# Down product of an MLP turned: hidden activations as the stationary operand, 512 weight columns as the moving one, closing norm along the free axis

**Trace summary.** How to read it: one execution, slowest core, us unless ns; L and a number is a source line. 1 busy time by engine, 2 the same in 40 slices (tenths; PEclk the granted TensorE clock), 3 DMA queues, 4 the chain that set the end, 5 groups by cost and what they waited for, 6 DMA issues and landing times.

```text
span 2660.4 us, 57120 instructions
## 1 busy us (share of the span) xinstructions
PE 2580.0 (97%) x23854; PEld 2499.3 (94%) x23854; DVE 1020.3 (38%) x1377; ACT 1224.2 (46%) x1508; POOL 1895.4 (71%) x786
## 2 busy tenths in 40 slices
PE   6999999998999999999999999999899999999997
PEld 5999999898999999999898989999899999999997
DVE  3444455316666340315444453323481130220322
ACT  3454444555666554535344443445443343443443
POOL 3766677676666787756475756788688888888885
PEclk8999999999999999989999999999999999999998
DMA  4554455454444466545353545466465666666664
GB/s 169 153 157 143 143 156 154 135 175 128 143 143 139 149 189 207 154 122 162 105 165 114 158 121 151 139 189 212 147 186 174 184 183 189 184 187 185 183 188 136
DMA packets 120072, 425.62 MB, mean 160 GB/s; under 512 B 12720, under 2 KB 18992, under 8 KB 119600
## 3 DMA queue, kind: packets, MB, share of 16 engines
q1 hardware_dynamic: 115152, 416.55, 51.9%
q10 hardware_dynamic: 4704, 5.77, 0.7%
HBM read 418.07 MB, written 4.19 MB: 159 GB/s over the span
## 4 chain that ended last, share of the span: by engine, by line
PE 92%; DVE 4%; ACT 2%; issue 1%; DMA 0%; ACTq 0%; SPq 0%; DVEq 0%
PE ps L218 20%; PE ps L220 20%; PE ps L227 19%; PE ps L291 15%; PE ps L1833 3%; PE ps L282 3%; PE ps L278 2%; PE ps L277 2%; PE ps L1126 2%; ACT wh L199 1%; PE ps L809 1%; DVE hl L323 1%; PE ps L1725 1%; PE ps L1727 1%; PE ps L1733 1%
## 5 line engine op out<-in xcount | busy, mean ns | idle before, releaser
L2788 POOL TENSOR_TENSOR wl<-raw,wh 128x1024 fp32r<-128x1024 f32 x782 | 1895.2, 2445 | 743.4 <-ACT wh L199 742.7
L199 ACT ACTIVATE wh<-raw 128x2048 fp32r<-128x2048 f32 x391 | 748.1, 1913 | 635.1 <-PE ps L227 374.4
L218 PE MATMUL ps<-hh,wh 128*128 128x256 f32 (+1 forms) x3120 | 777.5, 287 | 18.9 <-DVE hl L323 15.9
L220 PE MATMUL ps<-hl,wh 128*128 128x256 f32 (+1 forms) x3120 | 774.0, 287 | 0.0
L218 PEld LDWEIGHTS ps<-hh,wh 128*128 128x128 f32 x3120 | 595.1, 191 | 25.2 <-issue 12.5
L220 PEld LDWEIGHTS ps<-hl,wh 128*128 128x128 f32 x3120 | 596.6, 191 | 0.0
L227 PE MATMUL ps<-hh,wl 128*128 128x256 f32 (+1 forms) x3120 | 406.9, 283 | 0.0
L227 PEld LDWEIGHTS ps<-hh,wl 128*128 128x128 f32 x3120 | 388.6, 188 | 0.0
L218 PE MATMUL ps<-gh,wh 128*128 128x256 f32 x1264 | 303.2, 281 | 0.0
L220 PE MATMUL ps<-gl,wh 128*128 128x256 f32 x1264 | 302.9, 281 | 0.0
L218 PEld LDWEIGHTS ps<-gh,wh 128*128 128x128 f32 x1264 | 238.2, 188 | 0.6 <-issue 0.6
(11 more groups left out here) (415 smaller groups left out, 3019.3 us busy)
## 6 DMA issues: line engine op xcount, KB each, us to landing
raw<-weights SPq DMA_DIRECT2D x782, 512.0 KB, 3.5
xT<-tokens SPq DMA_DIRECT2D x1, 2176.0 KB, 8.7
spill<-xT ACTq DMA_DIRECT2D x1, 2048.0 KB, 14.2
xT<-spill ACTq DMA_DIRECT2D x1, 2048.0 KB, 8.9
out<-xT SPq DMA_DIRECT2D x4, 512.0 KB, 2.9
C<-consts SPq DMA_DIRECT2D x1, 2000.0 KB, 11.9
arena<-lora ACTq DMA_DIRECT2D x4, 384.0 KB, 3.2
P<-params SPq DMA_DIRECT2D x1, 125.0 KB, 12.8
```

The source lines that it names most:

```text
L199: nc.scalar.activation(wh[:, m % 2, :, :].rearrange("p a b -> p (a b)"), raw[:, 2 * (m % 2):2 * (m % 2) + 2, :, :].rearrange("p a b c -> p ...
L218: nc.tensor.matmul(acc[0:m, 0:n], wh[:, slot, kt, 0:m], rh[:, kt, 0:n], start=(kt == kts[0]), stop=False)
L220: nc.tensor.matmul(acc[0:m, 0:n], wh[:, slot, kt, 0:m], rl[:, kt, 0:n], start=False, stop=False)
L2788: nc.gpsimd.tensor_tensor(wl[:, s // 2, h, :], raw[:, s, :, :], wh[:, s // 2, h, :].bitcast(F32), ALU.subtract)\
```

**Timings so far.**

| what | value |
|---|---|
| time, median of 3 runs | 2660.47 us (2654.58 to 2660.71) |
| span of the profiled execution | 2660.4 us |
| TensorE matmul busy | 2580.0 us, 97% of the span, 23,854 matmuls |
| TensorE weight load busy | 2499.3 us, 94% |
| GpSimd busy | 1895.4 us, 71% |
| ScalarE busy | 1224.2 us, 46% |
| VectorE busy | 1020.3 us, 38% |
| moved by DMA | 425.62 MB, 160 GB/s |
| chain that ended last | TensorE 92%, VectorE 4%, ScalarE 2% |

**Reference program.**

```python
D_MODEL, SEQ, D_FF = 2048, 256, 4 * 2048
def _rms_norm(x, gain):
    y = x * lax.rsqrt(jnp.mean(x * x, axis=-1, keepdims=True) + RMS_EPS)
    return y * gain
...
    hdn = jnp.square(jax.nn.relu(_rms_norm(x, norm_mlp_pre[l]) @ w_mlp_up[l]))
    x = x + _rms_norm(hdn @ w_mlp_down[l], norm_mlp_post[l])
```

**Patch.** The down product is turned. The stationary operand is now a 128 x 128 block of hidden activations (128 hidden features by 128 tokens), the moving operand is 512 columns of the down weights, and tokens come out on partitions. A weight tile covers 512 hidden features by 512 output features: 24 matmuls of 512 columns (4 blocks of hidden features x 2 blocks of tokens x 3 products) in place of 48 of 256. Four tiles in a row add into one pair of accumulator banks, so VectorE evicts 128 x 1024 once every four tiles. The host lays the down weights out accordingly, with the same number of tiles. x is turned to tokens on partitions by 32 transposes during the first down round, in groups of four, and copied out of the accumulators by VectorE. The gain of the closing norm comes as 128 equal rows (1 MB, one more load) and is multiplied in along the free axis during the last round; ScalarE squares with a row sum; the factor is a column, one number per token and half, used as a per-partition scalar. The output leaves as 128 x 2 x 2048.

```diff
@@ -226,6 +226,28 @@
                         pe.wait_ge(lo_done, 2 * q + kt // 8 + 1 + 2 * per * i)
                     ins = nc.tensor.matmul(acc[0:m, 0:n], wl[:, slot, kt, 0:m], rh[:, kt, 0:n],
                                            start=False, stop=(kt == kts[-1]))
+            return ins
+        def token_tile(pe, q, ahead, k, accs, rh, rl, late=()):
+            slot = q % 2
+            high, low = (x[:, slot, :, :].rearrange("p (k c) n -> p k (c n)", k=4) for x in (wh, wl))
+            for steps, count in late:
+                pe.wait_ge(steps.sem, count)
+            pe.wait_ge(hi_done, q + 1 + ahead)
+            for j in range(4):
+                for b, acc in enumerate(accs):
+                    tokens = slice(128 * b, 128 * b + 128)
+                    nc.tensor.matmul(acc, rh[:, 4 * k + j, tokens], high[:, j, :], start=(k == 0 and j == 0),
+                                     stop=False)
+                    nc.tensor.matmul(acc, rl[:, 4 * k + j, tokens], high[:, j, :], start=False, stop=False)
+            for j in range(4):
+                if j % 2 == 0:
+                    pe.wait_ge(lo_done, 2 * q + j // 2 + 1 + 2 * ahead)
+                for b, acc in enumerate(accs):
+                    tokens = slice(128 * b, 128 * b + 128)
+                    ins = nc.tensor.matmul(acc, rh[:, 4 * k + j, tokens], low[:, j, :], start=False,
+                                           stop=(k == 3 and j == 3))
             return ins
         ALL = range(KT)
@@ -2362,10 +2384,16 @@
                    t="sum all")
         SN2 = phase("hidden_norm", a="s0 s1 s2 s3", t="sum",
                     v="p0 h0 p1 h1 p2 h2 p3 h3 r1 r2 r3 f1 f2 mean square")
-        SO = phase("out_norm", a=" ".join(f"q{t} v{t}" for t in range(KT)) + " root", t="sum all",
-                   v=" ".join(f"s{t}" for t in range(1, KT)) + " var col p0 o0 p1 o1 p2 o2 p3 o3")
+        SO = phase("out_norm", a=" ".join(f"q{f}" for f in range(4)) + " root",
+                   v="g0 g1 g2 g3 all var col " + " ".join(f"o{f}" for f in range(4)))
+        SXT = phase("x_turned", t=" ".join(f"x{k}" for k in range(8)), v=" ".join(f"c{k}" for k in range(8)))
         fx = carve([("pair", PAIR), ("r", 4, 256), ("sq", 4, 256), ("mg", KT, 256), ("xg", KT, 256), ("sum", 256),
-                    ("both", KT), ("col", 2), ("mean", 2), ("square", 2)])
+                    ("both", KT), ("col", 2), ("mean", 2), ("square", 2), ("parts", 8)])
+        yt = og[:, :, :].rearrange("p a b -> p (a b)")[:, 0:4096].rearrange("p (b n) -> p b n", b=2)
+        xt = fx["xg"].rearrange("p a b -> p (a b)").rearrange("p (b n) -> p b n", b=2)
+        row = fx["mg"][:, 8:16, :].rearrange("p a b -> p (a b)")
+        yg = arena[:, PAIR:PAIR + 4096].rearrange("p (b n) -> p b n", b=2)
+        parts = fx["parts"].rearrange("p (b f) -> p b f", b=2)
         run, squares = fx["mg"][:, 0:4, :], (fx["mg"][:, 4:8, :], fx["mg"][:, 8:12, :])
         sums = ps[:, 6, 0:4].rearrange("p (a b) -> p a b", b=2)[:, :, 0]
         factor = ps[:, 7, 0:SEQ]
@@ -2514,11 +2542,22 @@
             rest(len(PIECES) - 1)
         SU = phase("mlp", a=" ".join(f"relu{t} hi{t}" for t in range(16)),
-                   v=" ".join(f"sq{t} lo{t}" for t in range(16)) + " " + " ".join(f"d{t}" for t in range(16)))
+                   v=" ".join(f"sq{t} lo{t}" for t in range(16)) + " d0 d1 d2 d3")
         fu = fx
         def mlp_pe(pe):
             A, V = SU["a"], SU["v"]
+            def turn_x(k):
+                b, f = k % 2, k // 2
+                if k < 2:
+                    pe.wait_ge(SN2["v"].sem, SN2["v"].at("h3"))
+                else:
+                    pe.wait_ge(SXT["v"].sem, SXT["v"].at(f"c{k - 2}"))
+                for j in range(4):
+                    ins = nc.tensor.transpose(ps[:, 4 + b, 128 * j:128 * j + 128],
+                                              xT[:, 4 * f + j, 128 * b:128 * b + 128], c("ident"))
+                ins.then_inc(SXT["t"].sem, SXT["t"].step(f"x{k}"))
             def body(i):
                 for t in range(2 if i == 0 else 0, 16):
@@ -2529,35 +2568,33 @@
                     if t >= 4:
                         pe.wait_ge(A.sem, A.at(f"relu{t - 4}", i))
                     elif ran(i - 1):
-                        pe.wait_ge(V.sem, V.at(f"d{t + 12}", i - 1))
+                        pe.wait_ge(V.sem, V.at(f"d{2 + t // 2}", i - 1))
                     tile(pe, "mlp", t, i, 32, [(ps[:, t % 4, :], hh, hl, ALL)], SEQ).then_inc(tile_done, 1)
-                pe.wait_ge(A.sem, A.at("hi11", i))
-                pe.wait_ge(V.sem, V.at("lo11", i))
-                for t in range(16):
-                    if t >= 4:
-                        pe.wait_ge(V.sem, V.at(f"d{t - 4}", i))
-                    tile(pe, "mlp", 16 + t, i, 32, [(ps[:, t % 4, :], gh, gl, ALL)], SEQ,
-                         late=() if t else ((A, A.at("hi15", i)), (V, V.at("lo15", i)))).then_inc(tile_done, 1)
+                for fb in range(4):
+                    accs = [ps[:, 2 * (fb % 2) + b, :] for b in range(2)]
+                    if fb >= 2:
+                        pe.wait_ge(V.sem, V.at(f"d{fb - 2}", i))
+                    for k in range(4):
+                        hidden = ((A, A.at(f"hi{4 * k + 3}", i)), (V, V.at(f"lo{4 * k + 3}", i)))
+                        token_tile(pe, FIRST["mlp"] + 16 + 4 * fb + k, 32 * i, k, accs, gh, gl,
+                                   late=hidden if fb == 0 else ()).then_inc(tile_done, 1)
+                        if i == 0 and k < 2:
+                            turn_x(2 * fb + k)
             mlp_opening(pe)
             for i in range(4):
                 body(i)
-            pe.wait_ge(SO["v"].sem, SO["v"].at(f"s{KT - 1}"))
-            column_sums(pe, fx["sum"], SO["t"])
-            pe.wait_ge(SO["v"].sem, SO["v"].at("col"))
-            spread_column(pe, fx["col"], SO["t"])
         def mlp_act(act):
             A, V = SU["a"], SU["v"]
-            def output(t):
-                Q, W = SO["a"], SO["v"]
-                act.wait_ge(V.sem, V.at(f"d{t}", 3))
-                if t >= 3:
-                    act.wait_ge(W.sem, W.at(f"s{t - 2}"))
-                nc.scalar.activation(ps[:, 5 + t % 2, 0:SEQ] if t else fx["sum"], og[:, t, 0:SEQ], ACT.Square)\
-                    .then_inc(Q.sem, Q.step(f"q{t}"))
-                nc.scalar.activation(fx["mg"][:, t, :], og[:, t, 0:SEQ], ACT.Copy, scale=p("mlp_post", t))\
-                    .then_inc(Q.sem, Q.step(f"v{t}"))
+            def output(f):
+                act.wait_ge(V.sem, V.at(f"d{f}", 3))
+                if f:
+                    act.wait_ge(SO["a"].sem, SO["a"].at(f"q{f - 1}"))
+                for b in range(2):
+                    ins = nc.scalar.activation(ps[:, 4 + b, :], yt[:, b, 512 * f:512 * f + 512], ACT.Square,
+                                               accum_out=parts[:, b, f:f + 1])
+                ins.then_inc(SO["a"].sem, SO["a"].step(f"q{f}"))
             def body(i):
                 if ran(i - 1):
@@ -2584,14 +2621,16 @@
                             act.wait_ge(SN2["v"].sem, SN2["v"].at("r1"))
                         nc.scalar.activation(squares[k % 2] if k else run, xT[:, 4 * k:4 * k + 4, 0:SEQ], ACT.Square)\
                             .then_inc(SN2["a"].sem, SN2["a"].step(f"s{k}"))
+                if i == 1:
+                    act.wait_ge(SN2["t"].sem, SN2["t"].at("sum"))
+                    act.dma_start(row, rows).then_inc(row_in, 16)
                 for t in range(14):
                     round_weights(act, "mlp", t + 18, i, 32)
-                    if i == 3:
-                        output(t)
+                    if i == 3 and t in (5, 9, 13):
+                        output((t - 5) // 4)
             for i in range(4):
                 body(i)
-            output(14)
-            output(15)
+            output(3)
             act.wait_ge(SO["v"].sem, SO["v"].at("var"))
             nc.scalar.activation(fx["col"], fx["col"], ACT.Sqrt)\
                 .then_inc(SO["a"].sem, SO["a"].step("root"))
@@ -2637,13 +2676,20 @@
                                                    op0=ALU.mult, op1=ALU.mult)\
                         .then_inc(N.sem, N.step("square"))
-            def output(t):
-                if t:
-                    dve.wait_ge(SO["a"].sem, SO["a"].at(f"q{t}"))
-                    if t > 1:
-                        dve.wait_ge(SO["v"].sem, SO["v"].at(f"s{t - 1}"))
-                    nc.vector.tensor_tensor(fx["sum"], fx["sum"], ps[:, 5 + t % 2, 0:SEQ], ALU.add)\
-                        .then_inc(SO["v"].sem, SO["v"].step(f"s{t}"))
+            def turned(k):
+                b, f = k % 2, k // 2
+                dve.wait_ge(SXT["t"].sem, SXT["t"].at(f"x{k}"))
+                nc.vector.tensor_copy(xt[:, b, 512 * f:512 * f + 512], ps[:, 4 + b, :])\
+                    .then_inc(SXT["v"].sem, SXT["v"].step(f"c{k}"))
+            def gained(f):
+                if f == 0:
```

(82 more changed lines are left out.)

**Estimate beforehand.** TensorE was taken as the bound, busy in every slice. From 2660.5 us, -18 for down tiles, +4 for transposes, +1 for the gain load and -4.5 for the tail gave 2643 us, range 2635 to 2654.

**After the run.** The edit hardly moved the run time (-0.24%).

The changed kernel takes 2654.28 us (median of 10 runs, 2650.75 to 2658.08) against 2660.6 us for the kernel before (median of 10, 2654.58 to 2665.9): ratio 0.9976, 95% interval 0.9966 to 0.9986. That is faster by 6.3 us; 17.6 were forecast.

A forecast was written before the change was run, and what follows sets the result against it.

The forecast's parts named there:

- the term of 12 ns for each matmul saved: Down tiles: about 12 ns of each matmul are fixed, so halving their number gives back 18 us over 64 tiles.
- strongest way to slower: Down product: fixed 12 ns scales with columns, gain products starve TensorE; near 2670 us; slower by over 0.3% given 0.05.
- matmuls of 272 columns: Check of the fixed 12 ns on the 272-column row: 125 ns against 113.3 + 12.
- The transposes: 32 transposes of x on top of the down product: 0.1 to 0.2 us each overlapped, +4 us.
- The load of the gain rows: The 1 MB load of gains may cost about 1 us of late weights.
- The tail: From last eviction to the end: 16.8 us becomes about 12.3, so -4.5 us.
- The feeders: Down tiles: feeders should keep up, GpSimd needing 4.8 us a tile, below the 5.41 of TensorE.
- The way to slower, gain products that block GpSimd for 6.9 us each: Gain products with SBUF operands, at 1.72 us per 256 columns, block GpSimd in three places and starve TensorE.
- the price of a 512-column matmul: Down tiles: a 512-column matmul estimated at 213.3 + 12 = 225 ns, a tile at 5.41 instead of 5.70 us.

**Why the gain was a third of the forecast.**

The main cause: the forecast took the part of a matmul's time above its columns at 2.4 GHz for a fixed cost per matmul, and it mostly isn't one. It divided: 256 columns at 2.4 GHz are 106.7 ns, starts stood 118.7 ns apart, so 12 ns are fixed and halving the number of matmuls saves 24 x 12 ns a tile. Measured, a 512-column matmul takes 233.3 ns and not 225, a down tile 5.60 us and not 5.41. With the old roles kept and only the width doubled, a matmul takes 234.3 ns, so what is really saved by each matmul dropped is 2 x 118.7 - 234.3 = 3 ns; in the turned roles, where 256 columns take 120.0 ns and 512 take 233.3, it is 6.7 ns. The rest grows with the columns: the term of 12 ns for each matmul saved was too large by 5 to 9 ns. Over 64 tiles the change gives back 64 x (5.696 - 5.600) = 6.1 us where 18 were forecast.

The forecast had named this cause itself, as the first half of its strongest way to slower: that the 12 ns scale with the columns and the gain vanishes. It gave 0.05 to slower and 0.11 to a change of less than 0.3% either way; the measured one is 0.24%.

What the rest is made of: with the same matmuls on packed 2-byte operands starts stand 215.8 ns apart, on 2-byte operands in every second place 226.7, on the 4-byte ones 233.3, and with zeros as activations still 233.3. The last down tile shows that traffic of others isn't needed for it either: after 2638 us GpSimd has finished and no load is left, and the low part of 8 matmuls, 2.03 us with the last one's 0.39, is still (2.03 - 0.39) / 7 = 234 ns a start. So the operand's format and spacing carry 17.5 of the 20 ns above 512 cycles at 2.4 GHz (213.3 ns). Whether it is the moving stream, the stationary load or both was not tried, as every run changed both. The weight loads show 188 ns each on 4-byte operands, 97 on every second place and 98 packed, so the 10.9 ns between the last two are not a longer load.

The Trainium skill, page "TensorE: Matmul & The Clock Gate", section "Back-to-back issue gap", gives N / 2.4 + 2.5 ns for N columns at the warm clock as the spacing of a matmul taken by itself, 215.8 ns for 512, and about 131 ns a matmul for a stream of weight loads and matmuls. The packed 2-byte run, which is such a stream, measures 215.8 ns: it agrees with the first and not with the second. With 4-byte operands this case measures 233.3. Where they differ, the measurement decides.

The forecast had checked its 12 ns on matmuls of 272 columns, and saw them confirmed: 125 ns against 113.3 + 12. That test couldn't tell: 16 more columns are 6.7 ns at 0.417 ns each and 7.2 ns at 0.448, and both the reading of 125 (whole tiles of 6.025 us give 125.5) and the 118.7 carry some tenths. The line that was extended over 256 columns had been tested over 16.

The turned roles cost nothing to speak of. 256 columns take 118.7 ns with activations moving and 120.0 with weights moving; 512 take 234.3 and 233.3. The kernel with everything of the change but the width stands at 1.0001 of the one before, interval 0.9984 to 1.0017.

The transposes were sized about rightly: 109 ns each, 3.5 us in all against 4 forecast. The forecast took 0.1 to 0.2 us each as a guess, but the spacing could be read before: in the kernel before, five transposes of the same shape in a row take 0.71 us, (0.71 - 0.27) / 4 = 0.11 us each.

```profile
647.95 0.71 PE L1160 MATMUL ps<-C,arena 128*128 128x128 f32 x5
```

The load of the gain rows had been given 1 us and cost none: it ran in the second down round, where the tiles take 5.600 us like the others.

The tail was sized rightly: from the last eviction to the end 16.8 us before and 12.6 after, against 12.3 forecast. Eight passes of 1.22 us over 1024 columns became eight of 0.67 over 512 (5.39 us for 1024 x 4 outputs, since product and sum are one instruction with a column as the scalar), and summing over partitions and spreading back through TensorE fell away.

The feeders kept up, as forecast: matmuls fill the down stretches at a granted clock of 1.00, with GpSimd busy for 48.7 of 57 us. The way to slower, gain products that block GpSimd for 6.9 us each, didn't come. The forecast had read 1.72 us per 256 columns as the speed of the activations' squares on VectorE beside GpSimd; the trace shows a wait and then a fast pass. Timeline of the changed kernel, GpSimd and VectorE around a square (first two lines) and around a gain product (last three):

```profile
2487.63 4.75 POOL L2837 TENSOR_TENSOR wl<-raw,wh 128x1024 fp32r<-128x1024 f32 x2 [0.90 <-ACT wh L199]
2490.97 1.69 DVE L2698 TENSOR_TENSOR arena<-arena 128x256 f32<-128x256 f32 x1 [3.44 <-ACT arena L2611]
...
2594.00 4.77 POOL L2837 TENSOR_TENSOR wl<-raw,wh 128x1024 fp32r<-128x1024 f32 x2 [0.83 <-ACT wh L199]
2598.80 1.23 DVE L2690 TENSOR_TENSOR arena<-og,arena 128x1024 f32<-128x1024 f32 x1
2599.61 2.68 POOL L2837 TENSOR_TENSOR wl<-raw,wh 128x1024 fp32r<-128x1024 f32 x1 [0.83 <-ACT wh L199]
```

The square starts while GpSimd works and ends at 2492.66, 0.28 us after GpSimd's end at 2492.38; its shortest in the run is 0.41 us. The gain product starts 0.03 us after GpSimd's pair has ended (2598.77), takes 1.23 us for four times the columns, and the GpSimd instruction that starts 0.42 us before the product's end shows 2.68 us in place of 2.4. All three products that had GpSimd beside them fell into the gap between its tiles in this way.

The forecast's sum was 18 + 4.5 - 5 = 17.5 us. With the measured terms it is 6.1 + 4.2 - 3.5 = 6.8, and 7.6 with a gain that the forecast didn't have: in the kernel before, the first down tile of each round took 0.19 us more, waiting for the last hidden activations, and the turned one does not. The medians differ by 6.3 us, with an interval of 3.7 to 9.0. The range missed because the step that carried its width, the price of a 512-column matmul, was treated as known.

**What to carry to other kernels.**

What a matmul costs beyond its columns has to be split by two widths that lie far apart before it is called a fixed cost; if no such pair stands in the trace, the whole remainder may grow with the columns, and both ends belong in the range. A kernel whose TensorE is full gains little from wider 4-byte matmuls at the same column count: a down tile 1.3% (old roles) to 2.8% (turned roles) here. Putting tokens on partitions shortened the closing norm by 4.2 us and cost 3.5 us of transposes, so the two nearly cancel unless the turned operand is there already.

**What the runs showed of the hardware.**

- Starts of dense matmuls with 4-byte operands and a 128 x 128 stationary block at a granted clock of 1.00: 118.7 ns for 256 columns, 125.5 for 272, 233.3 to 234.3 for 512. With packed 2-byte operands 512 columns take 215.8 ns, with 2-byte operands in every second place 226.7.
- The same 256-column instructions ran at 5.687 us a tile in some rounds and at 5.653 in others, in the changed kernel and again with zeros as activations; what sets this was not found.
- A transpose of 128 x 128 float32 between dense matmuls cost 109 ns, where it shows 270 to 282 ns.
- A weight load of 128 x 128 shows 188 ns with 4-byte numbers and 97 to 98 ns with 2-byte ones, packed or in every second place; the matmul spacing of 233.3, 226.7 and 215.8 ns does not follow it.
- VectorE's passes with both operands in SBUF and GpSimd's instructions held each other up: a 128 x 256 square that began inside a GpSimd instruction took 1.69 us and ended 0.28 us after it, a 128 x 1024 product that began in GpSimd's gap took 1.23 us, and the GpSimd instruction that began before its end took 2.68 us in place of 2.4.
